# Expert weights read in runs of eight neighbouring rows in a decoder step with a mixture of experts

### What does this kernel compute?

```python
def moe(x, w_router, w_gate, w_up, w_down):
    ...
    h = jax.nn.silu(jnp.einsum('nd,edf->nef', xt, w_gate)) * jnp.einsum('nd,edf->nef', xt, w_up)
    y = jnp.einsum('nef,efd->nd', h * gate.astype(h.dtype)[..., None], w_down)
```

### What does the change do?

Before, partition p of SBUF held rows p, 128 + p, 256 + p, ... of an expert's gate matrix and of its up matrix, each row a run of 256 numbers (1 KB), gate and up side by side. Now partition p holds the eight neighbouring rows 8p to 8p + 7, which are one run of 8 KB in memory and in SBUF; all of gate comes ahead of all of up. The load of the down weights is as before. For the contraction to fit, transpose k now takes columns k, k + 8, k + 16, ... of the slot rows, and matmul k reads its 512 moving columns as two runs of 256 that lie 8 KB apart.

```diff
         def load_expert(sp, e, i):
 
             def src(w):
-                return (w[0, e] if isinstance(e, int) else w[0, bass.ds(e, 1)].rearrange("o a b -> (o a) b")
-                        ).rearrange("(k p) n -> p k n", p=P)
-            gu = at(R_EW[i], KD, 2, F)
-            sp.dma_start(gu[:, :, 0, :], src(w_exp_gate)).then_inc(ew_in[i], 16)
-            sp.dma_start(gu[:, :, 1, :], src(w_exp_up)).then_inc(ew_in[i], 16)
-            sp.dma_start(at(R_EW[i] + KD * 2 * F, F // P, D), src(w_exp_down)).then_inc(ew_in[i], 16)
+                return w[0, e] if isinstance(e, int) else w[0, bass.ds(e, 1)].rearrange("o a b -> (o a) b")
+            gu = at(R_EW[i], 2, KD * F)
+            sp.dma_start(gu[:, 0, :], src(w_exp_gate).rearrange("(p k) n -> p (k n)", p=P)).then_inc(ew_in[i], 16)
+            sp.dma_start(gu[:, 1, :], src(w_exp_up).rearrange("(p k) n -> p (k n)", p=P)).then_inc(ew_in[i], 16)
+            sp.dma_start(at(R_EW[i] + KD * 2 * F, F // P, D), src(w_exp_down).rearrange("(k p) n -> p k n", p=P)
+                         ).then_inc(ew_in[i], 16)
...
                 for k in range(KD):
                     ins = nc.tensor.transpose(psum[4 + k // 4][:, (k % 4) * P:(k % 4 + 1) * P],
-                                              x_slot[:, k * P:(k + 1) * P], ident[:])
+                                              x_slot[:].rearrange("p (d k) -> p k d", k=KD)[:, k, :], ident[:])
...
                 for k in range(KD):
-                    ins = nc.tensor.matmul(psum[0][:], xT_slot[:, k, :], arena[:, bass.ds(w_at + k * 2 * F, 2 * F)],
+                    gu = arena[:, bass.ds(w_at, 2 * KD * F)].rearrange("p (c k n) -> p c k n", c=2, k=KD)[:, :, k, :]
+                    ins = nc.tensor.matmul(psum[0][:].rearrange("p (c n) -> p c n", c=2), xT_slot[:, k, :], gu,
                                            start=(k == 0), stop=(k == KD - 1))
```

### Where does the old version spend its time?

The page is one execution under the profiler, slowest core; times in us unless marked ns, Lnnn a source line. Parts: engine busy times, 40 slices in busy tenths (PEclk is TensorE's granted clock), DMA queues, the critical chain, the costliest instruction groups (busy, mean ns, idle before and its releaser), DMA issues.

```text
span 1185.7 us, 15017 instructions
## 1 busy us (share of the span) xinstructions
PE 1105.6 (93%) x4726; PEld 603.6 (51%) x4727; DVE 492.5 (42%) x1019; ACT 412.4 (35%) x761; POOL 133.2 (11%) x201
## 2 busy tenths in 40 slices
PE   8999999999999979999999899997689999999990
PEld 7745755444566524446455445555534444444440
DVE  2111343336655521441335222235503656566564
ACT  0101332446432235443332010112023565665652
POOL 4100000000000010000000000000012434334342
PEclk9999999999999979999999799998589999999996
DMA  8312341432220041015703732224175689888731
GB/s 241 105 36 80 135 143 71 165 116 83 76 71 1 3 90 49 28 47 9 213 9 95 255 131 83 71 62 134 54 260 205 210 289 388 292 290 283 272 129 54
DMA packets 120300, 157.93 MB, mean 133 GB/s; under 512 B 30618, under 2 KB 93402, under 8 KB 120218
## 3 DMA queue, kind: packets, MB, share of 16 engines
q1 hardware_dynamic: 92778, 103.98, 28.3%
q10 hardware_dynamic: 16416, 30.17, 7.0%
q0 software_dynamic: 11056, 23.10, 5.7%
HBM read 139.47 MB, written 52.73 MB: 162 GB/s over the span
## 4 chain that ended last, share of the span: by engine, by line
PE 65%; DMA 11%; DVE 7%; issue 7%; SPq 4%; ACT 3%; POOL 1%; ACTq 1%; DVEq 0%; POOLq 0%
PE psum_all L1448 19%; PE psum_all L1959 10%; PE psum_all L1564 7%; DMA arena<-slot_rows,partner_now 5%; PE psum_all L1519 4%; PE psum_all L1595 3%; PE psum_all L1629 3%; PE psum_all L2045 3%; DMA arena<-x_scratch,tok_now 2%; PE psum_all L1653 2%; DVE arena L2744 1%; SPq L790 1%; PE psum_all L1621 1%; SPq L793 1%; PE psum_all L1592 1%
## 5 line engine op out<-in xcount | busy, mean ns | idle before, releaser
L1448 PE MATMUL psum_all<-arena 128*128 128x512 f32 (+7 forms) x800 | 233.4, 463 | 0.6 <-DMA arena<-in_w_in 0.6
L2045 PE MATMUL psum_all<-arena 128*128 x400 | 180.7, 606 | 3.0 <-DMA arena<-in_w_exp_gate 1.4
L1448 PEld LDWEIGHTS psum_all<-arena 128*128 128x128 f32 (+1 forms) x800 | 130.0, 181 | 90.5 <-issue 63.2
L1959 PE MATMUL psum_all<-arena 128*128 128x512 f32 (+1 forms) x288 | 120.9, 602 | 1.1 <-DMA arena<-in_w_out 1.1
L2045 PEld LDWEIGHTS psum_all<-arena 128*128 128x128 f32 x400 | 75.7, 194 | 90.8 <-issue 90.6
L1118 ACT ACTIVATE psum_all<-psum_all,neg_max 128x128 f32<-128x128 f32 (+7 forms) x96 | 65.7, 684 | 104.9 <-DVE neg_max L2177 104.6
L1564 PE MATMUL psum_all<-arena 128*128 128x384 f32 (+1 forms) x288 | 92.5, 474 | 0.0
L2033 PE MATMUL psum_all<-arena 128*128 x200 | 90.2, 593 | 1.2 <-ACT arena L1393 1.2
L1959 PEld LDWEIGHTS psum_all<-arena 128*128 128x128 f32 (+1 forms) x288 | 51.2, 187 | 64.6 <-issue 63.0
L1564 PEld LDWEIGHTS psum_all<-arena 128*128 128x128 f32 x288 | 53.2, 190 | 35.9 <-issue 6.5
L2177 DVE TENSOR_REDUCE neg_max<-psum_all 128x1 f32<-128x128 f32 (+7 forms) x96 | 65.1, 719 | 1.7
(11 more groups left out here) (412 smaller groups left out, 1468.1 us busy)
## 6 DMA issues: line engine op xcount, KB each, us to landing
slot_rows<-slot_rows ACTq DMA_DIRECT2D x8, 2048.0 KB, 8.6
arena<-in_w_exp_gate SPq DMA_DIRECT2D x16, 1024.0 KB, 8.3
arena<-in_w_exp_up SPq DMA_DIRECT2D x16, 1024.0 KB, 11.7
arena<-in_w_exp_down SPq DMA_DIRECT2D x16, 1024.0 KB, 14.5
slot_rows<-arena ACTq DMA_DIRECT2D x24, 512.0 KB
arena<-in_x_prompt SPq DMA_DIRECT2D x16, 512.0 KB, 4.1
arena<-in_w_in SPq DMA_DIRECT2D x2, 2048.0 KB, 11.9
arena<-in_cache_nsa_kv SPq DMA_DIRECT2D x64, 64.0 KB, 1.8
```

What stands on the lines that cost most here:

```text
L1448: ins = nc.tensor.matmul(row_bank(j)[p0:p0 + n, 0:cn], xT[:, k, tok0(t):tok0(t) + n], wv[:, k, c0:c0 + cn], start=(k == 0), stop=(k == KD ...
L1959: ins = nc.tensor.matmul(psum[2 * (t % 2) + i][p0:p0 + n, :], lhs, wo[:, k, i * 512:(i + 1) * 512], start=(k == 0), stop=(k == KD - 1), ti ...
L2045: ins = nc.tensor.matmul(psum[0][:], xT_slot[:, k, :], arena[:, bass.ds(w_at + k * 2 * F, 2 * F)], start=(k == 0), stop=(k == KD - 1))
```

### How long did it take before?

| quantity | value |
|---|---|
| time, median of 3 runs | 1187.12 us (1186.31 to 1188.84) |
| profiled execution: time, span | 1187.49 us, 1185.7 us |
| TensorE matmuls busy | 1105.6 us, 93% of the span |
| TensorE weight loads busy (beside matmuls) | 603.6 us, 51% |
| VectorE, ScalarE, GpSimd busy | 492.5, 412.4, 133.2 us |
| mean granted TensorE clock | 0.956 of full speed |
| DMA packets | 120300 for 157.93 MB, 93402 of them under 2 KB |
| loads of gate, up, down: issues, size, median to landing | 16 each, 1024 KB each; 8.3, 11.7, 14.5 us |

### What was expected?

The prediction took TensorE to bound the expert stage, from about 860 us to the end. It summed -2.5 to 0, 0 to 2.8 and 1 to 2 us to about +1.4 us: 1188.5 us, between 1184 and 1207 us.

### What happened to the run time?

The edit cost 1.9% of the run time.

The kernel became slower: 1209.96 us (1207.14 to 1210.57) against 1186.86 us, a ratio of 1.0187 with a 95% interval of 1.0167 to 1.0207 (four runs of each; the three behind the 1187.12 us above are among them).

The account below looks back on a forecast made before the run.

Parts of the forecast that it names:

- Loads off the path: Expert stage: weight loads mostly don't set the end, as TensorE is the limit; faster loads give back at most 2.5 us.
- the term for the gathers: First gather of the expert stage, which TensorE waits for: beside packets of 8 KB it may land 1 to 2 us later.
- The turning from every eighth column: Transposes of slot rows in the expert stage: strided weight loads may stay hidden; if they doubled the 28.0 us, about 1213 us.
- Two runs of moving columns: The 400 matmul passes reading their moving operand as two runs of 256 columns: 0 to 2.8 us more.

### Why was the prediction wrong?

**The cause.** The kernel took 1209.96 us and not 1186.86 us because the expert loads came in runs of 8 KB: the gathers that GpSimd issues beside such loads landed later, and TensorE waited. With the eight neighbouring rows and the turning kept and the runs cut to 1 KB, it took 1188.99 us; with runs of 4 KB, 1197.40 us. TensorE's wait for the gather of slot rows went the same way: 1.1 us before the change, 1.5 us with runs of 1 KB, 5.5 us with 4 KB, 10.7 us with 8 KB. VectorE's wait for partner rows was 9.3, 6.1, 13.1 and 18.3 us.

**Loads off the path: right of the loads, wrong as a conclusion.** The prediction read from a busy TensorE that the loads of weights are off the path that sets the end, and that faster ones give back at most 2.5 us. They did land 0.9 to 1.6 us sooner, for no gain. But what is off the path still shares the DMA engines with what is nearly on it. Each tile needs its slot rows gathered within one tile's time, about 11.4 us (the hidden-layer matmuls of two tiles start 11.40 us apart when nothing is late), and the gather starts only after the rows of the tile before are turned. Before the change, from 944 us on, TensorE turned the rows 7.7 to 8.7 us after their gather was issued, and the seven slowest gathers took 7.1 to 7.8 us of it: under 1 us was to spare. The longest gather of the stage took 8.0 us before and 11.0 us after.

**The step that failed: the term for the gathers.** The prediction saw that a gather beside packets of 8 KB may land 1 to 2 us later, and counted it once, for the first gather of the stage. That one moved by about 0.2 us. Of the later ones, in every turn of the loop, four took 10.1 to 11.0 us; three of them were issued within 0.3 us of an expert's loads, one 2.3 us ahead. TensorE's named waits in this stage, most of them for these gathers or for copies that came late, add up to 24.7 us, before 7.4 us. That is 17.3 us of the 22.7 us by which the span of the profiled execution grew (1185.7 to 1208.4 us); the prediction had 1 to 2. The gathers of partner rows stood in no term at all. They set when VectorE and ScalarE are done with a tile, and so when they copy the turned rows of the next and when GpSimd issues its next gather: one gather of slot rows slipped from 1.05 us ahead of the loads to just behind them and took 11.0 us for 4.7. (The sum has a slip too: its terms run from -1.5 to 4.8 us, whose middle is 1.65 and not 1.4 us. It changes nothing here.)

**The clock.** Two of the waits also cost clock. In the windows of 1 us after the wait of 3.15 us (columns: busy us of TensorE, its weight loads, VectorE, ScalarE and GpSimd, granted clock, DMA share, GB/s):

```profile
958.00:959.00 1.00, 0.96 (x8) 0.77 (x7) 0.00 (x0) 1.00 (x2) 0.00 (x0) 1.00 1.02 406
959.00:960.00 1.00, 0.73 (x1) 0.50 (x2) 0.58 (x2) 0.73 (x2) 0.18 (x1) 0.55 0.97 385
960.00:961.00 1.00, 1.00 (x2) 0.34 (x1) 1.00 (x2) 0.00 (x0) 0.82 (x1) 0.50 0.20 78
```

After the idle 3.15 us the granted clock fell from 1.00 to 0.50, that is from 2.4 to 1.2 GHz, and the eight matmuls of the down weights took 5.29 us for 3.60. The same happened after the wait of 2.50 us that ended at 1087.68 us (5.18 us for 3.60). After the wait of 2.72 us that ended at 1035 us the clock stayed at 1.00. Over the stage these matmuls are 3.4 us longer (93.6 against 90.2). With 17.3 us of waits, and 0.8 us for the transposes of the slot rows, this makes 21.5 of the 22.7 us.

**The turning from every eighth column: named as the strongest way to the slow side, and not the reason.** The prediction put 1213 us on it, close to what came, but by another mechanism. The weight loads did get longer, 193 ns for 145, and the matmuls hid nearly all of it: 28.8 us of turning for 28.0. With the transposes reading neighbouring columns again beside the runs of 8 KB (other products, the same work) the kernel still took 1207.54 us. A time that fits is no proof of the mechanism that foretold it.

**Two runs of moving columns: in the range.** The prediction put 0 to 2.8 us on them, from two groups of matmuls that differ in their weights as well. The hidden-layer matmuls took 180.8 us for 180.7, at 606 ns each as before.

**How far the early issue is to blame.** With 1 KB packets SyncE was held at the issue of down for 3 to 6 us; with 8 KB all three loads were out after 1.3 us. With 8 KB and up and down held until gate had landed, the kernel took 1202.50 us, so early issue is a part of the loss, up to 7.5 us, unless the shifted start of the loads is what helped. It can't be the whole: with 4 KB, all three loads issued within about 2 us, it took 1197.40 us.

**What stays open.** How the engines divide themselves between the queues is seen in no row. The Trainium skill, page "DMA: Bandwidth & Descriptors", section "Queues, rings and completion order", says that each engine goes around its queues and switches only after a whole packet. That fits one pair of stretches: with long runs in the queue of the loads, the gather's queue had 15.5% of the engines where it had 17.2%, and its rows landed 10.6 us after the issue, not 7.7. Whether such a packet grows with the run, no row shows, and the first two gathers of the stage, also beside loads in runs of 8 KB, landed in 8.2 and 7.5 us for 8.0 and 8.0. So that long runs take the share of the gathers is argued; that the length of the runs is the cause of the loss is shown.

### What carries over to other kernels?

Before making a bulk load's packets longer, ask what short, latency-bound transfers run beside it, and how much slack each has in every turn of the loop, not at the start alone: here the first gather moved by 0.2 us, while the slowest later ones had under 1 us to spare and four came to take 10 to 11 us. When the DMA engines have several queues to serve, shorter runs in the bulk load can be worth more than faster bulk: 1 KB, 4 KB and 8 KB gave 1189, 1197 and 1210 us with the same bytes. And a wait that the profile puts down to "issue" or to weights is to be checked against the copy that last wrote the operand: a constant distance behind it (1.56 to 1.60 us in seven stalls here) tells what is really waited for.

### What did the hardware show beyond that?

A weight load of 128 fp32 columns that lie 32 bytes apart takes 193 ns, against 145 ns for neighbouring columns, and behind transposes it stays nearly hidden. Cutting the number of packets of the gate and up loads from 1024 to 128 each brought their landing forward by only 0.9 us (8.3 to 7.4) and 1.4 us (11.7 to 10.3): the longer run bought little speed for the load itself.
